# First weights loaded beside the first x pairs, and another order of pieces in the first step

### What does this kernel compute?

```python
u = rms_norm(x, attn_norm_g) @ w_in            # (B, L, 1792)
q, k, v, cb, cc, cx, mq = jnp.split(u, SPLIT_IDX, axis=-1)
q = rms_norm(q per head); k = rms_norm(k per head)
a = window attention of q over k, v with a learned sink
cy = cb * causal_conv(cc * cx, 3 taps)
mk, mv = split(rms_norm(mem) @ w_mem_kv)       # 256 memory tokens
mo = attention of rms_norm(mq) over rms_norm(mk), mv
mix = concat(rms_norm(a), rms_norm(cy), rms_norm(mo))
h = x + mix @ w_out
gate, up = split(rms_norm(h, ffn_norm_g) @ w_gate_up)
y = h + (silu(gate) * up) @ w_down
```

### Which lines change?

The product of the first weight tile is called in three calls instead of one, with the same matmuls in the same order. Weight tile 0 waits for nothing, tile 1 for the third pair of x instead of the fourth, the third and fourth pair of x for the second pair, the memory tokens for weight tile 1 instead of 0, and x of the second group for k's product instead of q1's. In the lists of the first step on TensorE, ScalarE and VectorE some pieces change places.

```diff
--- before.py
+++ after.py
@@ -434,6 +434,6 @@
 
-            def raw_pair():
+            def raw_pair(kcs):
 
                 wv = tile("in", 0, 0)
-                for kc in range(8):
+                for kc in kcs:
                     w.wait_ge(*v_xr.at(kc))
@@ -484,3 +484,5 @@
                 piece = inputs_of(0)
-                raw_pair()
+                raw_pair((0, 1, 2, 3))
+                raw_pair((4, 5))
+                raw_pair((6, 7))
                 xsums(0)
@@ -501,11 +503,11 @@
                 memory_values(0, 0)
+                memory_sums(0, 0)
                 values(0, 0)
-                memory_sums(0, 0)
                 scores(0, 1)
                 piece("cc1")
+                scores(0, 2)
                 values(0, 1)
-                scores(0, 2)
                 piece("m0")
+                values(0, 2)
                 scores(0, 3)
-                values(0, 2)
                 piece("cx1")
@@ -516,4 +518,5 @@
                 scores(0, 4)
+                scores(0, 5)
                 piece("cb0")
-                scores(0, 5)
+                scores(0, 6)
                 values(0, 4)
@@ -521,3 +524,2 @@
                 values(0, 5)
-                scores(0, 6)
                 direct_sums("conv", 0, ones256, 2)
@@ -1114,10 +1116,10 @@
                 piece(0, ".q2")
-                piece(0, "k")
-                piece(0, ".q3")
                 token_square(0)
                 token_square(1)
+                piece(0, "k")
                 token_square(2)
-                piece(0, "v")
+                piece(0, ".q3")
                 piece(0, ".k")
                 token_square(3)
+                piece(0, "v")
                 token_norm(0)
@@ -1129,4 +1131,4 @@
                 exps(0, 1)
+                weigh(0, 0)
                 piece(0, "cc1")
-                weigh(0, 0)
                 exps(0, 2)
@@ -1139,5 +1141,5 @@
                 piece(0, "m1")
-                weigh(0, 3)
                 piece(0, ".m1")
                 exps(0, 4)
+                weigh(0, 3)
                 xsquare(1, 1)
@@ -1145,4 +1147,4 @@
                 weigh(0, 4)
+                exps(0, 6)
                 direct_squares("conv", 0)
-                exps(0, 6)
                 weigh(0, 5)
@@ -1529,9 +1531,8 @@
                 xscale(0, 0, 2)
-                piece(0, ".q0")
                 xscale(0, 2, 4)
                 xscale(0, 4, 6)
+                piece(0, ".q0")
+                piece(0, ".q1")
                 xscale(0, 6, 8)
-                piece(0, ".q1")
                 piece(0, "k")
-                piece(0, "v")
                 piece(0, ".q2")
@@ -1549,10 +1551,10 @@
                 piece(0, "cx1")
+                divide(0, 2)
+                item(3)
+                piece(0, ".m0")
+                piece(0, ".m1")
                 convolution(0, 0)
                 convolution(0, 1)
-                divide(0, 2)
-                piece(0, ".m0")
-                item(3)
                 convolution(0, 2)
                 convolution(0, 3)
-                piece(0, ".m1")
                 divide(0, 3)
@@ -1560,12 +1562,11 @@
                 item(4)
+                divide(0, 4)
                 gated(1)
-                divide(0, 4)
                 item(5)
+                divide(0, 5)
+                lift(0, 6)
+                out_scale(0, "conv", 0, 2)
                 xgather(1, 1)
-                divide(0, 5)
-                out_scale(0, "conv", 0, 2)
-                lift(0, 6)
                 divide(0, 6)
                 out_scale(0, "a", 0, 2)
-                out_scale(0, "a", 2, 4)
                 xgather(1, 2)
@@ -1573,2 +1574,3 @@
                 e.tensor_tensor(out=xs[1][:, 0, :], in0=xs[1][:, 0, :], in1=xs[1][:, 1, :], op=ALU.add).then_inc(*v_add.mark(1, "xp"))
+                out_scale(0, "a", 2, 4)
                 out_scale(0, "mem", 0, 1)
@@ -1769,6 +1771,4 @@
                     w.wait_ge(*emptied(n - NW))
-                if n == 0:
-                    w.wait_ge(*ld_x[XBUF[0][0]].at(0))
                 if n == 1:
-                    w.wait_ge(*ld_x[XBUF[0][3]].at(0))
+                    w.wait_ge(*ld_x[XBUF[0][2]].at(0))
                 e.dma_start(out=wb[n % NW][:, 0:src.shape[-1]], in_=src).then_inc(*ld_w[n % NW].mark(n))
@@ -1846,4 +1846,6 @@
             for i in range(4):
+                if i == 2:
+                    w.wait_ge(*ld_x[XBUF[0][1]].at(0))
                 load_x(0, i)
-            e.wait_ge(*ld_w[0].at(0))
+            w.wait_ge(*ld_w[1].at(1))
             for i in range(4):
@@ -1851,3 +1853,3 @@
             e.dma_start(out=cv[:], in_=cv_in).then_inc(*ld_cv.mark())
-            e.wait_ge(*mm_in.at(0, "q1"))
+            w.wait_ge(*mm_in.at(0, "k"))
             for i in range(4):
```

### What does the profiler show before the change?

The page is one execution under the profiler, slowest core; times in us unless marked ns, Lnnn a source line. Parts: engine busy times, 40 slices in busy tenths (PEclk is TensorE's granted clock), DMA queues, the critical chain, the costliest instruction groups (busy, mean ns, idle before and its releaser), DMA issues.

```text
span 3040.3 us, 64669 instructions; the slowest of 8 cores (3036.5 to 3040.3 us)
## 1 busy us (share of the span) xinstructions
PE 2996.1 (99%) x24846; PEld 2327.3 (77%) x24846; DVE 1491.2 (49%) x2399; ACT 1376.3 (45%) x1991; POOL 495.7 (16%) x908
## 2 busy tenths in 40 slices
PE   6899999999999999999999999999999999999999
PEld 4677777777777777777777777777777777777777
DVE  6626436264362744626355272643626436263463
ACT  6616445164552635436264361644516355263520
POOL 1112112121121211212111121111212112121111
PEclk9999999999999999999999999999999999999999
DMA  9787969779697896979979798796977969788696
GB/s 187 117 126 119 158 104 149 121 126 157 99 153 115 137 151 102 152 128 174 162 137 159 115 141 131 115 143 108 148 122 124 144 101 151 115 134 142 122 159 115
DMA packets 163305, 407.55 MB, mean 134 GB/s; under 512 B 48192, under 2 KB 56768, under 8 KB 163008
## 3 DMA queue, kind: packets, MB, share of 16 engines
q0 software_dynamic: 142464, 378.59, 79.8%
q1 hardware_dynamic: 20544, 24.82, 2.9%
HBM read 768.73 MB, written 14.20 MB: 258 GB/s over the span
## 4 chain that ended last, share of the span: by engine, by line
PE 97%; DMA 1%; DVE 1%; ACT 1%; issue 0%; SPq 0%; DVEq 0%; ACTq 0%; POOLq 0%
PE ps L371 66%; PE ps L689 23%; PE ps L661 2%; PE ps L381 2%; PE ps L419 1%; PE ps L593 1%; PE ps L650 1%; DMA x<-memT 1%; PE ps L618 1%; DMA w<-WA 0%; PE ps L638 0%; PE ps L557 0%; PE ps L546 0%; DMA x<-xT 0%; PE ps L601 0%
## 5 line engine op out<-in xcount | busy, mean ns | idle before, releaser
L371 PE MATMUL ps<-mx,w 128*128 128x288 bf16 x12608 | 1556.3, 286 | 1.4 <-ACT rs L848 0.9
L371 PEld LDWEIGHTS ps<-mx,w 128*128 128x128 bf16 x12608 | 1232.9, 98 | 317.3 <-issue 5.0
L689 PE MATMUL ps<-act,w 128*128 128x288 bf16 x5632 | 717.2, 286 | 0.0
L1728 DVE TENSOR_TENSOR act<-ps,rs 128x576 bf16<-128x576 f32 x330 | 250.0, 758 | 910.6 <-PE ps L371 887.9
L1066 ACT ACTIVATE rs<-ps 128x576 f32<-128x576 f32 x330 | 214.9, 651 | 1010.7 <-PE ps L371 1010.5
L689 PEld LDWEIGHTS ps<-act,w 128*128 128x128 bf16 x5632 | 548.8, 98 | 147.1 <-issue 5.8
L1774 POOL DMA_DIRECT2D w<-WA x536 | 285.0, 533 | 1698.1 <-PE ps L371 1292.3
L371 PE MATMUL ps<-xa,w 128*128 128x288 bf16 x3248 | 418.9, 287 | 2.3 <-ACT rs L848 2.0
L371 PEld LDWEIGHTS ps<-xa,w 128*128 128x128 bf16 x3248 | 317.1, 98 | 87.5 <-issue 4.9
L1774 POOL DMA_DIRECT2D w<-WD x256 | 135.3, 529 | 822.6 <-PE ps L371 434.1
L952 ACT ACTIVATE pT<-ps 128x1024 bf16<-128x1024 f32 (+1 forms) x192 | 182.4, 1002 | 31.1 <-PE ps L593 28.2
(11 more groups left out here) (175 smaller groups left out, 2030.7 us busy)
## 6 DMA issues: line engine op xcount, KB each, us to landing
w<-WA POOLq DMA_DIRECT2D x536, 512.0 KB, 8.1
w<-WD POOLq DMA_DIRECT2D x256, 352.0 KB, 4.8
x<-xT SPq DMA_DIRECT2D x16, 576.0 KB, 11.3
yT<-x SPq DMA_DIRECT2D x15, 576.0 KB, 7.1
mkcTs<-mkcT POOLq DMA_DIRECT2D x16, 128.0 KB, 10.7
vall<-mvc POOLq DMA_DIRECT2D x64, 32.0 KB, 10.1
x<-memT SPq DMA_DIRECT2D x4, 256.0 KB, 16.7
o_mk<-den SPq DMA_DIRECT2D x6, 128.0 KB, 10.5
```

The source lines that it names most:

```text
L371: m = e.matmul(ps[u][:, 512 * b:512 * b + H], wv[:, kc, co:co + 128], src[:, kc, H * si:H * si + H], start=kc == 0, stop=kc == 7)
L689: m = e.matmul(ps[0][:, 512 * si:512 * si + H], wv[:, k % 11, :], act[:, k, H * si:H * si + H], start=k == 0, stop=k == NJ - 1)
L1728: e.tensor_tensor(out=halves(act[:, j, :]), in0=u2(UPS[j % 2][1]), in1=halves(rs[rs_slot.get((s, "silu", j), 0)][:]), op=ALU.mult).then_in ...
```

### How fast was the old version?

| what | value |
|---|---|
| time, median of 3 runs | 3043.49 us |
| lowest, highest | 3042.44, 3634.3 us |
| the profiled execution's own time | 3041.9 us |
| its span on the slowest core | 3040.3 us (all cores 3036.5 to 3040.3) |
| TensorE matmuls busy | 2996.1 us, 99% of the span |
| VectorE, ScalarE, GpSimd busy | 49%, 45%, 16% |
| mean granted TensorE clock | 0.997 to 0.998 on all cores |
| matmuls busy from 0 to 10, 10 to 20, 20 to 30, 30 to 40 us | 0.00, 2.99, 8.51, 6.59 us |
| matmuls busy from 80 to 100, 125 to 160 us | 12.46, 35.00 us |

### What was predicted before the run?

The prediction took nearly unbroken TensorE work to bound all but the first 100 us. At most 1 us at the keys and 2 us from the new order made about 3: 3043.5 - 3 = 3040.5, given as 3040 us, 3034 to 3045 8 times in 10.

### Faster or slower?

Change in run time: +0.35%.

| | before | after |
|---|---|---|
| time, median of 7 runs | 3043.66 us | 3053.71 us |
| ratio after to before | | 1.0035, interval 1.0025 to 1.0044 |
| span of the profiled execution, slowest core | 3040.3 us | 3052.5 us |
| spans of the 8 cores | 3036.5 to 3040.3 us | 3045.6 to 3052.5 us |
| first scores start, mean of the 8 cores (range) | 41.6 us (40.1 to 42.7) | 49.6 us (47.4 to 52.4) |

The change made the kernel slower by about 10 us, a third of a per cent. The last two rows are read from the trace of each core: the first matmul of the scores, and VectorE's first addition of `outputs`. They say where the time went. In some executions one die's clock is lower; the medians count these and the ratios leave them out. Until the first scores 8.0 us are lost, from there to the first addition another 2.7, together 10.7 us; all the rest of the program, 2,940 us of it, runs as it did.

What follows compares the result with a forecast made beforehand.

Steps and rivals of the forecast that it cites:

- Where it acts: The change acts only in the first 100 us; the other 2,940 us are nearly unbroken TensorE work, so little can be won.
- The weights earlier gain 3 us at the sums: At the start, weights asked for beside two x pairs: sums start at about 20 instead of 23.40 us, 3 us gained.
- The tokens asked for at 20 to 21 us, k squared at 36 to 38, so that the keys come at most 1 us earlier: Before the keys: later token request and two token squares ahead of k on ScalarE take back most of the 3 us gain.
- The new order brings 2 us: Between 60 and 80 us vector work holds TensorE up; scores and exponentials forward, convolution later, gain 2 us.
- The other side: Strongest way to be slower: token loads landing at 42 us or later hold up ScalarE before the keys, 3 us net, 3046.5.

### Why was the prediction wrong?

The predicted time was 3040 us, with 3034 to 3045 us; measured were 3053.71 us against 3043.66 before. The forecast was a gain of 3 us, 1 us at the keys and 2 us from the new order of pieces. Neither was there: the loads cost some 6 us and the order some 4.

**Where it acts: right.** The prediction placed everything in the first 100 us. VectorE's first addition of an output block to x, at 101.6 us before, comes 10.7 us later, and the time grew by 10.0.

**The main cause.** The memory tokens are asked for when weight tile 1 has landed, where they were asked for when tile 0 had. Tile 1 itself now waits, at one remove, for pair two of x: pair three is asked for when pair two has landed, tile 1 when pair three has. In the mean of the cores the tokens are so asked for at 24.4 us instead of 16.3 (26.30 instead of 16.85 on the slowest), and as TensorE's sums of their squares stand ahead of the first scores in every version of the list, the attention starts 8.0 us later. With that single wait put back to tile 0, the kernel took 3048.57 us: 5.1 us are back, of 10.9 over the 3042.76 us that the kernel before took beside it. The tokens then went out ahead of weight tiles 1 to 7 and each landed within 4.9 to 9.3 us of its request, instead of up to 21.8. With the old lists and only the new load waits the kernel took 3049.21 us, 6.4 us over the kernel before; with the new lists and only the old load waits 3046.75, 4.0 over. By these medians the load waits are the larger part of the loss, the tokens' request the larger part of that, and the order of the pieces a second part. The first addition to x says the same, 6.1 us late with the load waits alone and 3.4 with the lists alone; the intervals of the two ratios overlap.

**"The weights earlier gain 3 us at the sums": the gain was not there.** The prediction put pair two of x at 11 us, pair four at 17 to 18, and the sums at 20 instead of 23.40. On the slowest core pair two was there at 13.4 us, pair three at 18.4 and pair four by 21.1, and the sums started at 23.67. TensorE began its product at 13.2 us instead of 17.0 and spent the head start waiting twice for x, 3.4 us together. On four of the eight cores the raw product's last matmul came at 20.2 to 20.6 us, so they gained; in the mean it came at 21.9 us instead of 22.2. The mistake was to price only the sharing with tile 0 and a small delay for asking later. A load that is asked for when another lands costs its transfer and the whole way from request to landing: 5.01 us for pair three on the slowest core, 3.6 to 5.2 over the cores. Before, with all four pairs asked for at once, they landed about 2.5 us apart on the slowest core, the first at 7.33 us and the fourth at about 14.9. (The prediction took 15.54 us for the fourth; that is ScalarE's square of it, which waited for VectorE and not for the load.) The Trainium skill, page "DMA: Bandwidth & Descriptors", section "Anatomy of one DMA — SWDGE (gpsimd) path", states for loads that GpSimd asks for a fixed cost of about 2 us each, most of it completion. The x pairs are asked for by SyncE, on another path, so this is a comparison of size only: the difference is 2.5 us on the slowest cores, less on others, and no run here splits it into parts.

**"The tokens asked for at 20 to 21 us, k squared at 36 to 38, so that the keys come at most 1 us earlier": this is the step that failed.** That the later request takes the gain back was seen and stated. The size was not: the tokens were asked for at 22.3 to 26.5 us, k was squared at 37.5 to 41.7, 5.4 us later than before in the mean, and the first scores came 8.0 us later. The request is the landing of tile 1, and that was mis-sized: tile 1 was asked for at 16.5 to 18.9 us and took 5.5 to 7.6 us, where 20 to 21 us leaves about 5 us from the 15.49 us of before. It also priced the wrong piece, and this is a fault of mechanism: the sum goes by k's square and puts nothing for TensorE's sums of the tokens' squares. With the old lists and the new load waits k was squared at 31.9 to 35.7 us, ahead of the tokens, and TensorE still stood 8.7 us in front of those sums on the slowest core. With only ScalarE's order of these pieces set back, so that k was squared at 32.4 to 37.9 us, the kernel still took 3052.25 us. ScalarE's order was worth about 1.5 us, part of it v's copy, which it had put behind the last token square and for which the first scores waited 1.11 us; the rest were the tokens' sums, which no order of ScalarE's can bring ahead of the tokens.

**"The new order brings 2 us": the sign was wrong.** The new lists alone cost 4.0 us (ratio 1.0013, interval 1.0000 to 1.0025), of which 3.4 show at the first addition to x. The argument was that VectorE was busy for 18.66 of 20 us, so scores and exponentials should go ahead of the convolution. But the convolution was filling VectorE's waits for norm factors, and cb0's product TensorE's wait for exponentials. In the kernel before, moving the convolution alone cost 4.7 us at the first addition, moving two scores forward alone 3.6 us. Yet taking back either, or both, out of the new lists left at least 3.1 us of loss. What holds the lists up then is not shown; the candidates that the trace with both taken back names, the convolution's squares behind the last exponentials (one wait of 3.2 us on TensorE) and v's copy behind the keys (1.3 us), were not run alone.

**"The other side": seen, and too small.** It said that token loads landing at 42 us or later would hold up ScalarE in front of the keys, for 3046.5 us, 3 us net. The last of them were squared at 44.9 to 49.9 us, and the 3 us of gain at the start, against which a net price counts, were not there.

### What carries over to other kernels?

A load that waits for another load's landing is a link in a chain, and a transfer at its end pays for all the links. When one wait is moved, follow every request that hangs on it to the first piece that needs the data, here the tokens' sums in TensorE's fixed list, and ask what stands behind that piece. And look at what a small urgent load is asked for beside: the same token loads took up to 21.8 us from request to landing behind a run of seven weight tiles and at most 9.3 us ahead of it.

In hand-ordered lists a piece that looks off the path may be the filler of a wait; price a move by the wait that it opens as well as by the piece that it brings forward. And moves of such lists do not add up: the late convolution costs 4.7 us at the first addition alone, and taking it back out of the new lists gave 0.2 us, so taking one move back out of a set does not tell what it costs.

### What was not expected of the hardware?

Asking for less at a time made the transfers that were left only a little faster. Pair three of x, with only pair four behind it and no weights, took 3.6 to 5.2 us from request to landing, by core; the first pair of the kernel before, with three behind it, took 4.6 to 6.8. And around the request for pair three the DMA engines of the slowest core stood still for about 2 us, with 0 to 6 GB/s in three slices of 0.75 us in a row: nothing had been asked for until 13.37 us, and that request moved its first bytes only about 1.5 us later.

The place of a small load among large ones made more than a factor of two. The tokens' last transfer took 20.20 us for 256 KB, with the run of weight tiles asked for ahead of it and the DMA engines busy at a share of about 1.0. Asked for ahead of that run, the slowest token load took 5.8 to 9.3 us, by core. In the section "Queues, rings and completion order" of the page "DMA: Bandwidth & Descriptors" the Trainium skill states that each DMA engine takes turns between the queues that have work, packet by packet. The times are compatible with it; no run here varied the row length or the number of tiles, so how the turns share out the time is not shown.

The clock made the loss a little larger. In the product that follows the first scores, 16 matmuls took 3.82 us after a stretch with long waits and 3.45 us before, against 2.12 us for the same product at full speed: part of it ran at 1.2 GHz instead of 2.4. From 40 to 50 us the mean granted clock was 0.56 after and 0.83 before.
